# First sixteen weight units of each layer as bf16 copies on SyncE's queue, with 12 and 11 experts converted and the rows of a copy 256 bytes apart

## The chip, the cores and the metric

The kernel runs on the 8 cores of one Trainium2 chip. Every core computes 2048 of the 16384 tokens (and 128 tokens before them, which the causal parts need) through both layers, and holds all the weights in its own DRAM. The metric is the time of one execution on the device in microseconds (us), of the slowest core; the median over several runs is compared.

## The reference

```python
for l in range(DEPTH):                      # DEPTH = 2
    mix = hybrid_mixer(x, w_in[l], b_in[l], v_ln_g[l], v_ln_b[l], w_spatial[l], b_spatial[l],
                       conv_w[l], conv_b[l], gn_g[l], gn_b[l], w_out[l], b_out[l])
    x = layer_norm(DEEPNORM_ALPHA * x + mix, ln1_g[l], ln1_b[l])
    ffn = grouped_moe(x, w_router, router_bias, w_gate[l], w_up[l], w_down[l])
    x = layer_norm(DEEPNORM_ALPHA * x + ffn, ln2_g[l], ln2_b[l])
```

The mixer projects 1024 channels to 2048, gates half of them inside chunks of 128 positions, sends the other half through a causal convolution of width 31 with a norm over channels, and projects back to 1024. The router picks 2 of 16 experts for each token. An expert is `silu(t @ w_gate) * (t @ w_up)`, then `@ w_down`, with 1024 x 512 weights (twice) and 512 x 1024; each of the three is 2 MB in float32. All arrays are float32; the kernel multiplies in bf16.

## The kernel before

**Stages.** Each layer has a mixer stage and an expert stage. The mixer goes through 9 blocks (`BLK`: one tile of 128 tokens, then 8 of two tiles); in the profile of the kernel before it lasts about 50 us a block and fills TensorE. After each block the 128-token tiles of the result go to DRAM twice, as float32 (`x1d`) and as bf16 (`x1b`), and their router scores are worked out. Routing is done for groups of blocks (`GROUPS`); the last group is routed after the last block.

**The transition.** For every tile and choice GpSimd (POOL) scatters token numbers and gate values, 8 bytes a row, into the slot table `gd` in DRAM by an indirect DMA (`scatter_slots`, L1764). When all have landed, ScalarE (ACT) reads the table back (`gseg`, L1015), TensorE (PE) transposes it (L597, L598), VectorE (DVE) copies it to `tcol` and `gcol` (L1039), and POOL gathers the rows of the first experts from `x1b` by `tcol` (`gather`, L1775), three DMAs an expert. Between the routing and this step every engine reads the overflow flag from memory and branches past a fallback that isn't taken here.

**The expert stage.** For expert x: PE transposes the gathered rows (L608), does gate and up projections, transposes the rows of expert x + 1, and does the down projection. POOL gathers for expert x + 2, adds the results of expert x to `x1d` by indirect accumulating DMAs (`scatter_add`, L1787), and issues direct loads of units whose place has come free.

**Weights.** A unit is one of an expert's three matrices in bf16, 1 MB, in one of 16 places of an SBUF arena (`units`, unit u in place u % 16). Unit 3x is the gate matrix of the x-th expert, 3x + 1 up, 3x + 2 down. During the mixer the places hold the mixer's own weights (`wi` in 0 to 3, `wo` in 4 and 5) and its buffers (6 to 15). A unit comes in one of two ways:

- **direct**: POOL's queue reads the float32 matrix from DRAM and casts it into SBUF (`load_unit`, L1672). Before, these are experts 0, 1, 2, 3, 6, 9, 12 and 15 of the order.
- **staged**: during the mixer POOL's queue casts the float32 matrix into a bf16 copy in DRAM (`convert`, L1705), and in the expert stage SyncE's (SP's) queue loads the copy (`staged`, L1971). Before, these are the experts in `STAGED`, 8 a layer.

POOL issues three conversions a mixer block. In the last block (`last_step`) it takes ten direct loads, units 0 to 9, as the mixer's weights and buffers come free (`slot_free`), between its own work for the mixer; the last two, into places 4 and 5, stand between the two last groups' slot scatters:

```python
take_slot(l, 8)
take_slot(l, 9)
ln1_rstd(l, b, 0)
ln1_rstd(l, b, 1)
scatter_slots(l, GROUPS[-2])
take_slot(l, 4)
take_slot(l, 5)
scatter_slots(l, GROUPS[-1])
```

Units 10 and 11 are direct loads right behind the first two experts' gathers. SP loads `x`, stores `x1d` (L1946) and `x1b` (L1952) in the mixer, waits for the flag, branches, waits for all conversions (`S.wc`), and loads units 12 to 15, the next layer's parameters, and the other staged units as places come free.

**Queues.** POOL's DMAs all go through one software queue (q0 in the profile), SP's through q1, ACT's through q10. A queue is worked through in its order on each of the 16 DMA engines, which serve all of them.

## Time and profile before

| | us |
|---|---|
| median of 3 runs | 1869.04 (1865.19 to 1872.45) |
| the profiled execution: its own time | 1891.51 |
| its span, core 2 (the slowest of 1860.6 to 1889.9) | 1889.9 |
| mixer stage of layer 0 and of layer 1 in it | about 74 to 506, 987 to 1408 |
| from the last router scores to the first expert, layer 0 and 1 | 506 to 583, 1409 to 1490 |
| PE busy, of the span | 1301.1 (69%) |
| the 16 DMA engines' mean busy share, layer 0's mixer (74 to 424) and expert stage (611 to 965) | 0.66, 0.90 |

Times in the profile count from the span's start. A line of the timeline gives an instruction's start, its duration, engine, line and operation, and in brackets how long the engine sat idle before it and what ended that. The chain of waits is followed back from the last instruction; a piece of it that reads `DMA a<-b` is time in which the chain stood on that transfer. A queue's share is the time that its packets took, of 16 engines times the stretch, and may pass 100% in a short one.

### The profile page before, as it was taken

To read this page: it belongs to the slowest core of one execution; us is meant where nothing else is said; L and a number is where in the kernel's file an instruction comes from. 1 tells how busy PE (TensorE), PEld (TensorE's weight loads), DVE (VectorE), ACT (ScalarE), POOL (GpSimd) and SP (SyncE) were. 2 spreads that over 40 slices of the span, in tenths; PEclk is the share of its full clock that TensorE was granted. 3 is DMA by queue.
4 is the path that set the end of the run, shared out by engine and by line. 5 is a ranking of instruction groups with operands and counts; after the bars stand their busy time and mean duration, and the time that the engine had idled before them with its cause. 6 is when DMAs were issued, how large, how long until landed. Compare 5 with 4: busy or idle time off the path is not lost.

```text
span 1889.9 us, 28270 instructions; the slowest of 8 cores (1860.6 to 1889.9 us)
## 1 busy us (share of the span) xinstructions
PE 1301.1 (69%) x9554; PEld 927.6 (49%) x9554; DVE 816.3 (43%) x1870; ACT 524.1 (28%) x799; POOL 611.8 (32%) x722
## 2 busy tenths in 40 slices
PE   2888988998406576694829999799750576568840
PEld 2666766775304353463417677577630344345520
DVE  3636555455512121233265666666552122122228
ACT  0334333332002121231213333333310122123225
POOL 4222324223414342352223322423332333344321
PEclk8899998998657887897859999999965797798975
DMA  7996544846598988999745566585999899898666
GB/s 152 150 140 136 129 107 93 126 90 147 105 143 168 223 193 185 220 169 184 130 115 79 123 124 123 85 123 101 134 189 95 185 221 200 197 218 169 125 146 265
DMA packets 63807, 283.76 MB, mean 150 GB/s; under 512 B 16998, under 2 KB 17318, under 8 KB 48272
## 3 DMA queue, kind: packets, MB, share of 16 engines
q0 software_dynamic: 34560, 164.11, 55.6%
q1 hardware_dynamic: 27664, 112.98, 20.2%
q10 hardware_dynamic: 1408, 4.39, 0.7%
q8 instruction: 103, 1.69, 0.4%
q14 instruction: 72, 0.59, 0.1%
HBM read 334.58 MB, written 135.17 MB: 249 GB/s over the span
## 4 chain that ended last, share of the span: by engine, by line
PE 43%; DMA 25%; DVE 12%; issue 8%; POOL 5%; ACT 3%; another core or an unknown queue 2%; DVEq 1%; POOLq 0%; SPq 0%; ACTq 0%
PE ps L368 40%; DMA arena<-x1b,tcol 17%; DVE arena L1028 4%; DMA gd<-gab,idxs 4%; ACT arena L779 2%; DMA x1d<-arena,tcol 2%; PE ps L608 2%; DVE rsc L1036 1%; DVE arena L1036 1%; POOL arena L1775 1%; PE ps L499 1%; DMA lnp<-b_spatial 1%; ACT L779 1%; POOL gd L1764 1%
## 5 line engine op out<-in xcount | busy, mean ns | idle before, releaser
L368 PE MATMUL ps<-arena 128*128 128x256 bf16 (+4 forms) x7284 | 1087.7, 310 | 117.7 <-DVE arena L1028 46.2
L368 PEld LDWEIGHTS ps<-arena 128*128 128x128 bf16 x7284 | 715.5, 101 | 447.2 <-issue 176.7
L779 ACT ACTIVATE arena<-ps 128x384 f32<-128x384 f32 (+2 forms) x242 | 150.0, 625 | 581.7 <-PE ps L368 245.5
L1787 POOL DMA_INDIRECT x1d<-arena,tcol x96 | 152.2, 1586 | 414.0 <-ACT arena L779 349.9
L1036 DVE TENSOR_TENSOR arena<-arena,ps 128x384 bf16<-128x384 f32 x128 | 70.7, 554 | 260.7 <-PE ps L368 219.4
L608 PE MATMUL ps<-identb,arena 128*128 128x128 bf16 x768 | 65.4, 251 | 166.6 <-DMA arena<-x1b,tcol 166.2
L779 ACT ACTIVATE arena<-arena 128x1024 bf16<-128x1024 f32 (+2 forms) x115 | 119.5, 1047 | 184.8 <-DVE arena L1028 137.9
L1039 DVE COPY arena<-ps 128x1024 bf16<-128x1024 bf16 (+1 forms) x115 | 79.1, 688 | 199.1 <-PE ps L608 186.0
L779 ACT ACTIVATE arena<-ps,pcol 128x256 bf16<-128x256 f32 (+4 forms) x208 | 86.1, 461 | 276.5 <-PE ps L368 223.0
L608 PEld LDWEIGHTS ps<-identb,arena 128*128 128x128 bf16 x768 | 56.4, 113 | 176.1 <-issue 174.3
L1775 POOL DMA_INDIRECT arena<-x1b,tcol x96 | 100.1, 1042 | 117.1 <-DVE gcol L1039 88.6
L779 ACT ACTIVATE arena<-ps,gcol 128x512 f32<-128x512 f32 x128 | 85.8, 686 | 123.6 <-PE ps L368 85.5
L1028 DVE SCALAR_TENSOR_TENSOR arena<-ps,pcol,arena 128x256 bf16<-128x256 f32 (+4 forms) x140 | 59.8, 465 | 117.5 <-POOL arena L1661 60.6
L1668 POOL TENSOR_TENSOR l1r<-l1mv,mhalf 128x1 f32<-128x1 f32 x33 | 30.2, 915 | 237.1 <-DVE l1mv L1032 230.8
L779 ACT ACT_TABLE_LOAD x40 | 51.3, 1283 | 187.5 <-PE ps L608 148.1
L368 PE MATMUL ps<-wr,arena 128*128 128x16 f32 x528 | 74.7, 285 | 31.5 <-DVE arena L1039 31.1
L368 PEld LDWEIGHTS ps<-wr,arena 128*128 128x128 f32 x528 | 73.8, 224 | 35.7 <-issue 35.5
L1032 DVE TENSOR_SCALAR arena<-ps,gcol 128x512 f32<-128x512 f32 x64 | 47.7, 750 | 84.7 <-PE ps L368 72.2
L597 PE MATMUL ps<-ident,gseg 48*128 48x48 f32 x2 | 0.7, 325 | 117.0 <-DMA gseg<-gd 117.0
L1764 POOL DMA_INDIRECT gd<-gab,idxs x66 | 66.7, 1011 | 26.2 <-issue 18.8
L1028 DVE SCALAR_TENSOR_TENSOR arena<-arena,ps 128x1024 f32<-128x1024 f32 x33 | 40.3, 1220 | 73.5 <-PE ps L368 73.5
L1756 POOL TENSOR_TENSOR arena<-arena 128x256 bf16<-128x256 f32 (+1 forms) x68 | 43.2, 654 | 85.4 <-DVE arena L1028 83.7
(133 smaller groups left out, 1063.6 us busy)
## 6 DMA issues: line engine op xcount, KB each, us to landing
arena<-wst SPq DMA_DIRECT2D x48, 1024.0 KB, 16.4
x1d<-arena SPq DMA_DIRECT2D x33, 512.0 KB, 3.3
wst<-w_gate POOLq DMA_DIRECT2D x16, 1024.0 KB
wst<-w_up POOLq DMA_DIRECT2D x16, 1024.0 KB
wst<-w_down POOLq DMA_DIRECT2D x16, 1024.0 KB
arena<-w_up POOLq DMA_DIRECT2D x16, 1024.0 KB, 25.3
arena<-w_gate POOLq DMA_DIRECT2D x16, 1024.0 KB, 13.8
arena<-w_down POOLq DMA_DIRECT2D x16, 1024.0 KB, 35.6
```

The lines of the kernel that those rows point to most:

```text
L368: return e.matmul(out, lhsT, rhs, start=start, stop=stop)
L608: ins = e.transpose(pt[:, q, :], xit[slot][:, q * 128:(q + 1) * 128], identb[:, :])
L779: return e.activation(out=out, in_=in_, func=func, **kw)
L1028: return e.scalar_tensor_tensor(out=out, in0=in0, scalar=scalar, in1=in1, op0=op0, op1=op1)
L1032: return e.tensor_scalar(out=out, in0=in0, scalar1=s1, scalar2=None, op0=op0)
L1036: return e.tensor_tensor(out=out, in0=in0, in1=in1, op=op)
L1039: return e.tensor_copy(out=out, in_=in_)
L1668: return e.tensor_tensor(out=out, in0=in_, in1=mhalf[:, 0:k], op=ALU.pow)
L1756: e.tensor_tensor(out=yT[b % 2][:, h, 0:n], in0=stt_t[h % 2][:, 0:n], in1=guT[:, h, 0:n], op=ALU.mult).then_inc(S.xm, 1)
L1764: e.indirect_dma_start(out=gd[l], out_offset=bass.IndirectOffsetOnAxis(ap=idxs_a[l][:, icol(b) + j, h:h + 1], axis=0), in_=gab_a[l][:, 2 * ...
L1775: e.indirect_dma_start(out=xit[slot], out_offset=None, in_=x1b, in_offset=bass.IndirectOffsetOnAxis(ap=tcol[:, q:q + 1], axis=0), bounds_c ...
L1787: e.indirect_dma_start(out=x1d, out_offset=bass.IndirectOffsetOnAxis(ap=tcol[:, q:q + 1], axis=0), in_=yot[slot], in_offset=None, bounds_c ...
```

## The change

It has five parts. `DIRECT` replaces `STAGED`: 12 experts of layer 0 and 11 of layer 1 are converted, and experts 6, 9, 12, 15 (layer 0) and 6, 8, 10, 12, 14 (layer 1) stay direct. Units 0 to 9 (`HEAD`) are loaded by SP's queue before the flag, once all conversions have landed, and units 10 to 15 after it. The stores of `x1d` and `x1b` in the last block are issued by ACT (`xb_out`). A row of a copy is 4224 bf16 elements long, of which 4096 are used, so rows no longer touch. POOL spreads the 36 and 33 conversions over blocks 0 to 7 and 1 to 7 (`convert_some`), and its last step issues no loads.

```diff
-STAGED = (4, 5, 7, 8, 10, 11, 13, 14)
+DIRECT = ((6, 9, 12, 15), (6, 8, 10, 12, 14))
...
-    wst = [[nc.dram_tensor("wst%d_%d" % (l, u), [128, 4096], BF16).ap() for u in range(3 * len(STAGED))] for l in LAYERS]
+    wst = [[nc.dram_tensor("wst%d_%d" % (l, u), [128, 4224], BF16).ap()[:, 0:4096] for u in range(3 * (NE - len(DIRECT[l])))] for l in LAYERS]
...
+        HEAD = (1, 0, 3, 6, 7, 8, 9, 2, 4, 5)
...
+            def xb_out(l, b, j):
+                i = tile_no(b, j)
+                slot, val = xb_at(l, b, j)
+                w.wait_ge(S.n1, N_T[l, b, j])
+                e.dma_start(out=x1d[i * 128:(i + 1) * 128, :], in_=xt_[i % NXT]).then_inc(S.xs[i % NXT], 16)
+                xb_cast(l, b, j)
+                w.wait_ge(S.xb, N_T[l, b, j])
+                e.dma_start(out=x1b[i * 128:(i + 1) * 128, :], in_=xbt[slot]).then_inc(S.xbs[slot], 16)
+
             def last_step(l):
...
-                xb_cast(l, b - 2, 1)
+                xb_out(l, b - 2, 1)
...
+            def convert_some(l, b, part):
+
+                k = 3 * (b - l) + part
+                for n in range(len(STN[l]) * k // (24 - 3 * l), len(STN[l]) * (k + 1) // (24 - 3 * l)):
+                    convert(l, n)
...
-                convert(l, 3 * (b - l))
+                convert_some(l, b, 0)
...
-                if l > 0:
-                    for k in range(21, 24):
-                        convert(l, k)
-                take_slot(l, 1)
-                take_slot(l, 0)
...
                 scatter_slots(l, GROUPS[-2])
-                take_slot(l, 4)
-                take_slot(l, 5)
                 scatter_slots(l, GROUPS[-1])
...
                 gather(l, 0)
                 gather(l, 1)
-                load_unit(l, 10)
-                load_unit(l, 11)
...
-                for b in range(NBLK):
+                for b in range(NBLK - 1):
                     step(l, b)
...
-                b = NBLK - 1
-                for (b2, j) in ((b - 1, 1), (b, 0), (b, 1)):
-                    x1_store(l, b2, j)
-                    xb_store(l, b2, j)
+                w.wait_ge(S.wc, 16 * sum(len(STN[q]) for q in range(l + 1)))
+                for u in HEAD:
+                    slot_free(w, l, u)
+                    staged(l, u)
                 w.wait_ge(S.flag, l + 1)
...
-                w.wait_ge(S.wc, 16 * len(STN) * (l + 1))
-                for u in range(12, 16):
-                    staged(l, u)
+                mixed(w, l)
+                for u in range(10, NU):
+                    if u in STN[l]:
+                        staged(l, u)
```

On POOL, at the end of layer 0's last mixer block, this stood in a row (`arena<-w_gate` and its like are direct loads of units, `gd<-gab,idxs` the slot scatters, `l1r` a step of the layer norm):

```order
L1661 TENSOR_SCALAR arena<-arena,pcol 128x256 x4
L1672 DMA arena<-w_gate 128x4096
L1672 DMA arena<-w_up 128x4096
L1756 TENSOR_TENSOR arena<-arena 128x256 x4
L1672 DMA arena<-w_down 128x4096 x2
L1672 DMA arena<-w_gate 128x4096
L1668 TENSOR_TENSOR l1r<-l1mv,mhalf 128x1 x2
L1764 DMA gd<-gab,idxs 6144x2 x16
L1672 DMA arena<-w_up 128x4096
L1672 DMA arena<-w_down 128x4096
L1764 DMA gd<-gab,idxs 6144x2 x8
```

And this stands there now, up to the read of the flag:

```order
L1673 TENSOR_SCALAR arena<-arena,pcol 128x256 x4
L1774 TENSOR_TENSOR arena<-arena 128x256 x4
L1680 TENSOR_TENSOR l1r<-l1mv,mhalf 128x1 x2
L1782 DMA gd<-gab,idxs 6144x2 x24
L1900 TENSOR_LOAD flag
```

The loads are gone from POOL's queue, and the 24 last slot scatters follow one another.

On SP, the last stores of layer 0's mixer (block 7's) are now followed by the ten loads of the copies ahead of the flag (`arena<-wst_1` is the load of unit 1's copy):

```order
L1945 DMA x1d<-arena 128x1024
L1951 DMA x1b<-arena 128x1024
L1970 DMA arena<-wst_1 128x4096
L1970 DMA arena<-wst_0 128x4096
L1970 DMA arena<-wst_3 128x4096
L1970 DMA arena<-wst_6 128x4096
L1970 DMA arena<-wst_7 128x4096
L1970 DMA arena<-wst_8 128x4096
L1970 DMA arena<-wst_9 128x4096
L1970 DMA arena<-wst_2 128x4096
L1970 DMA arena<-wst_4 128x4096
L1970 DMA arena<-wst_5 128x4096
L2035 TENSOR_LOAD flag
```

Where these ten stand, five pairs of stores stood before; they are on ACT now.

On POOL, the conversions of layer 0's block 0 stood so among the mixer's work (the shape is the one in which the DMA instruction carries the copy):

```order
L1705 DMA wst_0<-w_gate 32x16384
L1668 TENSOR_TENSOR vr<-vr,mhalf 128x4
L1705 DMA wst_1<-w_up 32x16384
L1756 TENSOR_TENSOR arena<-arena 128x128 x4
L1705 DMA wst_2<-w_down 32x16384
```

and stand so now:

```order
L1717 DMA wst_0<-w_gate 128x4096
L1680 TENSOR_TENSOR vr<-vr,mhalf 128x4
L1717 DMA wst_1<-w_up 128x4096
L1717 DMA wst_2<-w_down 128x4096
L1774 TENSOR_TENSOR arena<-arena 128x128 x4
L1717 DMA wst_3<-w_gate 128x4096
```

There is one more in this block, and each goes in 128 rows of 4096 elements in place of 32 rows of 16384: rows that lie apart can't be joined.

## Rows read from the trace of the kernel before

**Rows 1.** The slowest core, and the page's queues: packets, MB, share of 16 engines
```profile
core 2: 1889.9 us, clock 0.837
...
q0 software_dynamic: 34560, 164.11, 55.6%
q1 hardware_dynamic: 27664, 112.98, 20.2%
```

**Rows 2.** The page's chain of waits, share of the span by line
```profile
PE ps L368 40%; DMA arena<-x1b,tcol 17%; DVE arena L1028 4%; DMA gd<-gab,idxs 4%; ACT arena L779 2%; DMA x1d<-arena,tcol 2%; PE ps L608 2%; DVE rsc L1036 1%; DVE arena L1036 1%; POOL arena L1775 1%; PE ps L499 1%; DMA lnp<-b_spatial 1%; ACT L779 1%; POOL gd L1764 1%
```

**Rows 3.** The chain in order of time: start us, us, what
```profile
531.26 31.70 DMA gd<-gab,idxs
563.03 9.34 DMA gseg<-gd
...
622.09 45.76 DMA arena<-x1b,tcol
...
1433.17 40.45 DMA gd<-gab,idxs
1473.68 5.48 DMA gseg<-gd
```

**Rows 4.** Timeline of POOL and SP, layer 0's transition
```profile
517.79 0.60 POOL L1672 DMA_DIRECT2D arena<-w_up  x1
518.37 0.60 POOL L1672 DMA_DIRECT2D arena<-w_down  x1
522.22 1.03 POOL L1764 DMA_INDIRECT gd<-gab,idxs  x1 [3.25 <-DVE gab L1036]
...
534.91 1.77 SPq L1971 DMA_DIRECT2D arena<-wst  x4
```

**Rows 5.** Timeline of DVE and SP at the transitions
```profile
573.06 0.21 DVE L1039 CAST tcol<-ps 128x48 int32<-128x48 f32 x1 [29.30 <-PE ps L598]
...
1423.66 0.15 DVE L1032 TENSOR_SCALAR flag<-flagf 128x1 int32<-128x1 f32 x1
...
1443.29 1.82 SPq L1971 DMA_DIRECT2D arena<-wst  x4
```

**Rows 6.** Queues from 505 to 510 us (first row) and from 545 to 550 us
```profile
q0 software_dynamic: 128, 0.00, 2.1%
...
q1 hardware_dynamic: 86, 0.66, 73.2%
q0 software_dynamic: 84, 0.00, 1.3%
```

**Rows 7.** DMA issues from 55 to 115 us, KB, us to landing; DVE's wait for it
```profile
lnp<-ln_b SPq DMA_DIRECT2D x1, 512.0 KB, 51.4
...
DVE arena L1028 <- DMA lnp<-ln_b: 8.9, 1, 8.9
```

**Rows 8.** Queues from 40 to 45 us (direct loads) and from 80 to 85 us (conversions)
```profile
q0 software_dynamic: 107, 0.88, 97.0%
...
q0 software_dynamic: 16, 0.52, 95.8%
q1 hardware_dynamic: 14, 0.06, 9.9%
```

**Rows 9.** Stretches: us, PE, PEld, DVE, ACT, POOL busy (x), PEclk, DMA share, GB/s
```profile
74.00:424.00 350.00, 317.54 (x2471) 241.33 (x2471) 180.97 (x502) 130.58 (x190) 103.27 (x157) 0.95 0.66 118
...
611.00:965.00 354.00, 232.28 (x1542) 146.83 (x1540) 100.49 (x147) 80.26 (x129) 121.67 (x100) 0.82 0.90 183
1518.00:1828.00 310.00, 224.26 (x1525) 142.60 (x1523) 71.15 (x113) 80.33 (x129) 114.80 (x92) 0.86 0.85 176
```

**Rows 10.** PE's timeline in layer 0's expert stage, at expert 4's rows
```profile
666.80 1.01 PE L608 MATMUL ps<-identb,arena 128*128 128x128 bf16 x8 [18.83 <-DMA arena<-x1b,tcol]
```

More of the change, by code:

```diff
@@ L292, in usrc @@
             return (wg_d, wu_d, wd_d)[m][l, ORDER[e_]]
-        STN = {u: n for n, u in enumerate(u for u in range(3 * NE) if u // 3 in STAGED)}
+        STN = [num(u for u in range(3 * NE) if u // 3 not in DIRECT[l]) for l in LAYERS]
+        HEAD = (1, 0, 3, 6, 7, 8, 9, 2, 4, 5)
+        ST_ORDER = [(l, u) for l in LAYERS for u in HEAD + tuple(u for u in range(10, 3 * NE) if u in STN[l])]
+        ST_N = {key: n for n, key in enumerate(ST_ORDER)}
         USES = {}
@@ L304, in build_program @@
         for key, slot in USES.items():
-            if key[0] != "u" or key[2] not in STN:
+            if key[0] != "u" or key[2] not in STN[key[1]]:
                 per[slot] += 16
@@ L310, in un @@
             if key not in UN_N:
-                n = STN[key[2]] + len(STN) * key[1]
+                n = ST_N[key[1], key[2]]
                 return S.us[n % NUS], 16 * (n // NUS + 1)
@@ L917, in last_step @@
                 gelu_v(l, b, 1)
-                xb_cast(l, b - 1, 0)
+                xb_out(l, b - 1, 0)
                 square(l, b, 1)
@@ L925, in last_step @@
                 gn_tanh(l, b)
-                xb_cast(l, b - 1, 1)
+                xb_out(l, b - 1, 1)
                 r_copy(l, b - 1, 1, 2)
                 r_copy(l, b, 0, 2)
-                xb_cast(l, b, 0)
+                xb_out(l, b, 0)
                 r_copy(l, b, 1, 0)
-                xb_cast(l, b, 1)
+                xb_out(l, b, 1)
                 r_exp(l, GROUPS[-1])
@@ L1703, in convert @@
             def convert(l, k):
-                u = [u for u in STN if STN[u] == k][0]
+                u = [u for u in STN[l] if STN[l][u] == k + 1][0]
                 e.dma_start(out=wst[l][k].rearrange("p (a b) -> p a b", a=2),
                             in_=usrc(l, u).rearrange("p (a b) -> p a b", a=2)).then_inc(S.wc, 16)
+            def convert_some(l, b, part):
+                k = 3 * (b - l) + part
+                for n in range(len(STN[l]) * k // (24 - 3 * l), len(STN[l]) * (k + 1) // (24 - 3 * l)):
+                    convert(l, n)
             def gate_affine(l, b, cc):
@@ L1810, in step @@
                         ln2_rstd(b + 1, j)
-                convert(l, 3 * (b - l) + 1)
+                convert_some(l, b, 1)
                 if p1:
@@ L1814, in step @@
                 gate_mix(l, b)
-                convert(l, 3 * (b - l) + 2)
+                convert_some(l, b, 2)
                 for g in GRP[l]:
@@ L1818, in step @@
                         scatter_slots(l, g)
-            def take_slot(l, s_):
-                slot_free(w, l, s_)
-                load_unit(l, s_)
             def last_step(l):
@@ L1837, in last_step @@
                 v_rstd(l, b, 1)
-                take_slot(l, 3)
                 ln1_rstd(l, b - 1, 1)
                 gn_affine(l, b)
-                take_slot(l, 6)
-                take_slot(l, 7)
                 gate_mix(l, b)
-                take_slot(l, 2)
-                take_slot(l, 8)
-                take_slot(l, 9)
                 ln1_rstd(l, b, 0)
@@ L1867, in take_unit @@
                 if u < 3 * NE:
-                    if u // 3 not in STAGED:
+                    if u // 3 in DIRECT[l]:
                         unit_free(w, l, u - NU)
@@ L1970, in staged @@
                     w.wait_ge(s_, n - 16)
-                e.dma_start(out=units[u % NU], in_=wst[l][STN[u]]).then_inc(s_, 16)
+                e.dma_start(out=units[u % NU], in_=wst[l][STN[l][u] - 1]).then_inc(s_, 16)
             def fallback(l):
@@ L2047, in sp_program @@
                     ln_load(l2b_bc, l2b_d[1], S.lnl2)
-                for u in STN:
+                for u in STN[l]:
                     if u >= NU:
```

## The prediction

> **What bounds the kernel now.** I read the cores first: core 2 is the slowest with 1889.9 us [rows 1], in step with the others, so one core's trace will do. The profiled execution took 1891.5 us and the median of the runs is 1869.0, 1.2% less; my terms are differences of some tens of us and are taken from the median unscaled.
>
> The chain of waits comes next. PE's matmuls hold 40% of it, which no part of this change touches. The second entry is the gathers of `x1b` with 17%, and the slot scatters have 4% [rows 2]. Both are small indirect DMAs on POOL's queue. The chain in order of time shows where: 31.7 us on the last slot scatter in layer 0 and 40.5 us in layer 1, each followed by the read of the table, 9.3 and 5.5 us, and then single gathers of up to 45.8 us [rows 3]. A transfer of 8-byte rows isn't that long by itself. From 505 to 510 us, with nothing ahead in the queue, POOL's scatters moved 128 packets at 2.1% of the engines [rows 6]: the queue kept pace with POOL, which issues one each 1.3 us. What stands ahead of the last eight is seen on POOL's timeline: two direct loads at 517.8 and 518.4, then the scatters from 522.2 on [rows 4]. The last scatter is issued at 531.3 and is over at 563.0 [rows 3], behind these loads and then beside four staged loads from 534.9 on [rows 4]. From 545 to 550 us the two queues moved 84 and 86 packets [rows 6]: one 8-byte packet for each 8 KB packet of SP's queue.
>
> The stretches say which stage has room. In layer 0's mixer (74 to 424) PE is busy 317.5 of 350 us and the DMA share is 0.66; in the expert stages PE is busy 232 of 354 and 224 of 310 us with a DMA share of 0.90 and 0.85 [rows 9]. So the mixer is PE's, the transitions are a chain of latencies in one queue, and the expert stage is mostly the DMA engines'.
>
> **The change part by part.**
>
> *Units 0 to 9 off POOL's queue (transitions).* In layer 0 the last group's scatters are ready at 522.2 as before, since DVE sets that [rows 4]. With nothing ahead of them they should be over 2 us after the last is issued, at 534. ACT reads the table once it is past its own branch; its time isn't shown, the nearest row is SP's first DMA behind the same branch at 534.9 [rows 4], so I take 537 for the read, in place of 563.0. That is 26 us. Against it, SP now issues six staged loads where four stood, and the first gathers run beside them; I take 4 us for it (three gathers among 8 KB packets). Layer 0: **-22**. In layer 1 the flag is written at 1423.7 and SP is behind its branch at 1443.3, 19.6 us later, while layer 0 took 13 [rows 5, 4]; its engines were full of loads then. I take the middle, 1440, for the read in place of 1473.7: 34 us, less 4 because the read itself will take layer 0's 9.3 us rather than 5.5 [rows 3], less 4 for the gathers. Layer 1: **-26**. Low end of both: the scatters keep a tail of 10 us that isn't the loads' doing, which leaves 12 and 16. High end: 26 and 34.
>
> *Narrower rows of the copies (start).* In layer 0 the load of `ln1_b`, issued at 58 us, lands 51.4 us later, and DVE waits 8.9 us for it at the end [rows 7]. In this stretch POOL's queue carries conversions: 16 packets for 0.52 MB, thus 32 KB each, against 107 for 0.88 MB of direct loads, 8 KB each [rows 8]. The engines take one packet of each queue in turn (84 against 86, above), so a 4 KB packet of SP waits behind 32 KB each time. With 8 KB packets the load needs a fraction of its 51 us and DVE's wait goes: **-9**, between 0 and -9.
>
> *More conversions (mixers).* From rows 8 a unit (1.05 MB) costs all 16 engines 5 x 0.97 x 1.05 / 0.88 = 5.8 us as a direct load and 5 x 0.958 x 1.05 / 0.52 = 9.7 us as a conversion in 32 KB packets. What it costs in 8 KB packets no row shows; I take 6 to 7, as it is now shaped like a direct load, and keep 5.8 and 9.7 as ends. Layer 0 has 12 more, 70 to 116 us of the engines. The mixer leaves 0.34 x 350 = 119 us free [rows 9], and the 24 old conversions become cheaper too. Their cover is PE's work; `x` is loaded a block (50 us) ahead. In layer 1, too, 33 stand in the blocks where 21 did (the last 3 stood in the last block). **0**, between -5 and +30. Behind the last conversion SP waits before the ten loads: 10 x 3.5 us (q1: 20.2% of 1889.9 us for 113 MB [rows 1], 3.4 us a MB) = 35 us. The places come free from 424 to 491, the experts need them at 550: hidden, with 50 us to spare. POOL's own work in the last block waits for DVE and PE at every step, so the ten issues of 0.6 us that leave it give nothing. ACT's ten stores cost 0.3 us each in gaps of ACT: 0.
>
> The Trainium skill ("DMA: Bandwidth & Descriptors", section on latency and other measured facts) has a pitch between rows that was padded by 192 bytes and stayed slow, and advises padding by some KiB. By that rule 256 bytes would give the DRAM side nothing, the start term would be 0, and the sum -40. The trace speaks for the other reading, as the shape of the packets changes and not only the addresses.
>
> *Units 10 and 11, and the direct experts (expert stages).* Two direct loads leave POOL's queue ahead of the third gather. PE's wait for expert 4's rows, 18.8 us [rows 10], should fall by 2 x 5.8. But the engines are nearly full for the whole stage [rows 9], and layer 0's later loads are the same twelve: what the first wait gives I expect the next to take back. Layer 0: **0**, low end -12. Layer 1 has 15 direct loads behind unit 16 where 12 stood: +3 x 5.8 - 3 x 3.5 = +7, and each stands ahead of gathers: **+8**, between -10 and +18.
>
> Sum: -9 - 22 - 26 + 0 + 0 + 8 = **-49**, so 1820 us.
>
> **The rivals.**
>
> *More is given (chance 0.20).* The expert stages keep what the first wait gives, and layer 1 doesn't pay for its extra direct expert: -9 - 26 - 34 - 12 - 10 = -91, 1778 us. For it: the waits for rows come in cycles of three experts, and a shorter first one moves all. Against it: DMA share of 0.90.
>
> *The transfers only change places (0.15).* The Trainium skill (the same page, section "Issuing engines are not separate DMA queues") says that all issuing engines' DMAs share the same 16 engines, and that issuing from another one only saves issue time. As a mechanism of this kernel: 21 more units are converted and then loaded, where they were loaded directly, and the second transfer of each adds 21 x 3.5 = 73 us of the engines; if the expert stage is bound by them throughout, the 22 and 26 us come back as longer waits for rows, and only the start and idle engine time are won: about 1855 us. For it: rows 9. Against it: the scatters' 31.7 us is their place in a queue [rows 3, 6].
>
> *Conversions become the bound (0.07).* The slower side: a conversion in 8 KB packets, beside SP's traffic, costs more than 12.5 us, so that 36 of them from 47 us on reach past 497, when the slot scatters are issued into the same queue. At 14 us they end at 551: the table is read at 560 as before, the ten loads come 35 us behind, and PE waits some 20 us for units; layer 1 (33 x 14 from 1000) gives nothing, and its mixer's loads of `x` come late. With a few us a block for these: 1890 us. Against it: 9.7 us even in the worst row.
>
> *The change does little (0.05).* The scatters' tail is a matter of the branch and of DRAM, and `ln1_b` is as late as before: 1865 us.
>
> **How the numbers follow.** The forecast has 0.53, the rivals 0.20, 0.15, 0.07 and 0.05. The forecast's own bounds are 1869 - 9 - 26 - 34 + 0 = 1800 and 1869 - 12 - 16 + 18 = 1859, and most of its chance lies from 1805 to 1845. The range leaves out the slower rival, the one of no effect and the far end of the first: 1784 to 1857. A measurement of this kernel can tell about 0.5% (9 us) from no change. Faster by more than that: the forecast nearly whole, the first rival and most of the second, 0.86. Within it: 0.07. Slower: 0.07.
>
> **What would show it.** In the new profile: the table's read at about 537 less 9 in layer 0 (flag to read 13 to 17 us in both layers), no DVE wait for `ln1_b`, conversions of 8 KB packets, the ten loads landed before the flag, the mixer's blocks as long as now, and the waits for gathered rows still there, in layer 1 every two experts rather than three. I am wrong if the expert stages get longer by what the transitions lose, if a wait for a unit (`arena<-wst`) appears on PE, or if the mixer's blocks take over 52 us.

## The result, and the profile after the change

The changed kernel takes 1916.7 us (median of 5 runs, 1915.3 to 1969.7), the kernel before took 1872.5 us on the same chip. Two of the five executions, 1953.9 and 1969.7 us, ran with a lower granted clock on some of the cores and are left out of the ratios here and below. The ratio is 1.022 with a 95% interval of 1.016 to 1.028: **slower**, by 41 us by the ratio (0.022 x 1869), where 49 us less were forecast. The interval lies wholly above 1; whether the loss is more than 2% it leaves open.

The page of the changed kernel, its execution of 1915.9 us: the span, the three DMA queues that carry data (packets, MB, share of 16 engines) and the chain by line.

```profile
span 1914.3 us, 28268 instructions; the slowest of 8 cores (1888.1 to 1914.3 us)
...
q0 software_dynamic: 39168, 164.11, 60.8%
q1 hardware_dynamic: 27808, 127.14, 22.7%
q10 hardware_dynamic: 4288, 12.26, 2.2%
...
PE ps L371 29%; DMA arena<-x1b,tcol 15%; DMA arena<-x1d 9%; DVE arena L1040 5%; ACT arena L782 3%; DMA x1d<-arena,tcol 2%; PE ps L611 2%; DVE rsc L1048 1%; DVE arena L1048 1%; DMA lnp<-b_spatial 1%; DMA gd<-gab,idxs 1%; ACT L782 1%; PE ps L502 1%; POOL x1d L1805 1%
```

Against [rows 1, 2] the slot scatters went from 4% to 1% of the chain, as meant. But PE's matmuls fell from 40% to 29%, and a new entry stands third: `arena<-x1d` with 9%, the loads of the mixer's input in layer 1. q0 moves the same 164 MB in a larger share.

The chain of the changed kernel in order of time (start us, us, what), its long steps:

```profile
232.72 19.90 another core or an unknown queue
...
290.30 26.64 another core or an unknown queue
...
353.71 30.23 another core or an unknown queue
...
574.26 11.80 DMA gd<-gab,idxs
586.13 7.29 DMA gseg<-gd
...
648.11 42.77 DMA arena<-x1b,tcol
...
1076.42 39.75 DMA arena<-x1d
...
1131.15 47.90 DMA arena<-x1d
...
1488.53 9.55 DMA gd<-gab,idxs
1498.15 6.88 DMA gseg<-gd
```

The last scatter takes 11.8 and 9.6 us where it took 31.7 and 40.5 [rows 3]. In exchange each mixer has steps of 20 to 48 us that were not there.

To see where the time is, I cut each core's trace at the same marks: the write of `flag` (end of a layer's mixer), the write of `tcol` (the expert lists are known), SP's first load of `x1d` for layer 1, and ACT's last loads of `x1d`. Lengths in us, each the median over the 8 cores of one profiled execution:

| | mixer L0 | transition | experts | mixer L1 | transition | experts | end | span |
|---|---|---|---|---|---|---|---|---|
| before | 528.5 | 44.1 | 379.0 | 468.8 | 51.3 | 339.5 | 62.2 | 1871.9 |
| after | 559.1 | 31.7 | 378.3 | 496.2 | 29.9 | 344.6 | 62.4 | 1904.6 |

(Medians of parts don't add up to the median span exactly.) The transitions gave 12 + 21 = 34 us, on the slowest cores more (51.4 to 29.3 us and 56.1 to 26.6 us, from `flag` to `tcol`). The mixers took 31 + 27 = 58 us back. The marks on the slowest core, by tile (duration min/median/max in ns, first and last start in us):

```profile
L1044 DVE TENSOR_SCALAR flag<-flagf x2: 146/146/147, 564.8 to 1479.1; 128x1 int32<-128x1 f32 x2
...
L1051 DVE CAST tcol<-ps x2: 207/208/208, 594.1 to 1505.7; 128x48 int32<-128x48 f32 x2
```

In [rows 5] they stand at 573.1 (`tcol`, layer 0) and 1423.7 (`flag`, layer 1). The transition itself, on POOL's timeline of the changed kernel (start, us, instruction, and in brackets the idle time before it and what ended it):

```profile
565.31 0.97 POOL L1782 DMA_INDIRECT gd<-gab,idxs  x1 [6.63 <-DVE gab L1048]
...
574.26 0.97 POOL L1782 DMA_INDIRECT gd<-gab,idxs  x1 [0.30 <-issue]
595.13 1.07 POOL L1793 DMA_INDIRECT arena<-x1b,tcol  x1 [19.90 <-DVE gcol L1051]
```

No load stands ahead of the scatters, and 19.9 us after the last issue the first gather leaves. The step of the forecast on the transitions held. What it has no term for is that all of this starts 43 us later than in [rows 4] (565.3 against 522.2).

So I read the mixer. First the stretch of [rows 9] again (us, PE, PEld, DVE, ACT, POOL busy, PEclk, DMA share, GB/s), changed kernel:

```profile
74.00:424.00 350.00, 290.78 (x2219) 221.99 (x2236) 163.84 (x474) 115.34 (x170) 101.32 (x152) 0.92 1.01 133
```

PE gets through 2219 matmuls in 350 us where it got through 2471, and the DMA share is 1.01 where it was 0.66. There is no free time of the DMA engines left. The DMA view of this stretch tells who has it (queue: packets, MB, share; then issues: KB each, median us from issue to landing). First before:

```profile
q0 software_dynamic: 1432, 24.13, 49.3%
q1 hardware_dynamic: 5431, 16.65, 16.0%
...
x1d<-arena SPq DMA_DIRECT2D x13, 512.0 KB, 3.2
arena<-x SPq DMA_DIRECT2D x11, 512.0 KB, 6.1
```

and after:

```profile
q0 software_dynamic: 4744, 32.26, 83.3%
q1 hardware_dynamic: 4531, 13.96, 16.9%
...
x1d<-arena SPq DMA_DIRECT2D x11, 512.0 KB, 45.1
arena<-x SPq DMA_DIRECT2D x11, 512.0 KB, 51.4
```

A load of `x` lands 51.4 us after its issue, not 6.1. Its bytes are the same. And a conversion isn't 6 to 7 us: 0.833 x 350 us / 32.26 MB x 1.05 MB = **9.5 us** of all 16 engines; before it was 0.493 x 350 / 24.13 x 1.05 = 7.5 us, in the 32 KB packets. Five us of the same stretch, from 260 to 265, while a load of `x` is under way:

```profile
q0 software_dynamic: 73, 0.47, 85.0%
q1 hardware_dynamic: 75, 0.15, 8.7%
...
arena<-x SPq DMA_DIRECT2D x1, 512.0 KB, 53.1
```

73 packets of one queue, 75 of the other: the alternation of [rows 6], but now the packets in between belong to conversions, and there is always one. Over the whole 350 us the counts are as even, 4744 to 4531. From this the mixer's pace can be put in packets. SP moves 24 packets for each engine and tile of 128 rows (8 each for the load of `x`, the store of `x1d` and that of `x1b`; 128 packets on 16 engines). In 350 us each engine served 4531 / 16 = 283 packets of q1, one per 1.24 us. A tile thus takes 24 x 1.24 = 30 us of turns, a block of two tiles 60 us. PE needs some 50. (The packets were counted in a mixer that already ran at this pace, so the sum doesn't show by itself that the queue sets it; the waits below and experiment 7 do.) SP's stores of `x1d` have the same pace: six intervals between 218.7 and 405.6 us make 31 us a tile; before, five intervals between 171.0 and 300.6 made 26. The Trainium skill ("DMA: Bandwidth & Descriptors", section "Queues, rings and completion order") says that an engine goes round the queues that have work, a whole packet at a time; the 73 and 75 packets agree.

Who pays is on ACT's timeline, on one line of it,

```profile
252.71 1.06 ACT L782 ACTIVATE arena<-arena 128x1024 bf16<-128x1024 f32 x1 [19.98 <-DMA arena<-x]
```

which is the cast of `x` ahead of PE's transposes, and in the waits of the changed kernel from 74 to 1420 us (us in total, times, longest):

```profile
ACT arena L782 <- DMA arena<-x: 114.4, 6, 30.3
...
DVE l2st L1235 <- DMA arena<-x1d: 55.3, 4, 21.3
```

The same view of the kernel before has 4.1 us of the first, once, and nothing of the second. The "unknown queue" steps of the chain are this wait: one runs from 232.7 for 19.9 us and ends when the cast at 252.7 starts. PE was busy 291 of the 350 us where it was busy 318, and its granted clock reads 0.92 of full speed there, not 0.95 [rows 9].

A load of 51.4 us is not long because of its own 8 packets an engine: 8 x 1.24 us are 10 us. It stands behind SP's other transfers in the same queue, and its issue waits too: before SP loads `x` into one of the eight buffers it waits until the store of `x1d` from that buffer has landed. SP's timeline has such a pair:

```profile
218.65 0.32 SPq L1945 DMA_DIRECT2D x1d<-arena  x1
...
263.88 0.33 SPq L1940 DMA_DIRECT2D arena<-x  x1
```

This store took 45.1 us to land, the load is issued at that moment and takes 53.1 us, and at 317.0 us ACT's cast ends a wait of 26.7 us for it. In the kernel before, a store took 3.2 and a load 6.1 us (medians).

### The profile page after: what moved, and what is told of

It is laid out like the page before. It is cut to its first block, busy times and chain, and to the rows that moved or that the text cites. A ratio compares the mean times of both kernels' runs of the same rounds, so it can differ in the third digit from the quotient of the medians.

```text
span 1914.3 us, 28268 instructions; the slowest of 8 cores (1888.1 to 1914.3 us)
## 1 busy us (share of the span) xinstructions
PE 1306.4 (68%) x9482; PEld 938.5 (49%) x9560; DVE 816.0 (43%) x1870; ACT 522.1 (27%) x799; POOL 618.8 (32%) x722
## 4 chain that ended last, share of the span: by engine, by line
PE 33%; DMA 29%; DVE 13%; issue 10%; another core or an unknown queue 6%; POOL 5%; ACT 4%; DVEq 1%; POOLq 0%; SPq 0%; ACTq 0%
PE ps L371 29%; DMA arena<-x1b,tcol 15%; DMA arena<-x1d 9%; DVE arena L1040 5%; ACT arena L782 3%; DMA x1d<-arena,tcol 2%; PE ps L611 2%; DVE rsc L1048 1%; DVE arena L1048 1%; DMA lnp<-b_spatial 1%; DMA gd<-gab,idxs 1%; ACT L782 1%; PE ps L502 1%; POOL x1d L1805 1%
## 5 line engine op out<-in xcount | busy, mean ns | idle before, releaser
L371 PE MATMUL ps<-arena 128*128 128x256 bf16 (+4 forms) x7214 | 1073.8, 309 | 122.1 <-DVE arena L1040 42.9
L371 PEld LDWEIGHTS ps<-arena 128*128 128x128 bf16 x7292 | 717.5, 101 | 444.9 <-issue 171.0
L1805 POOL DMA_INDIRECT x1d<-arena,tcol x96 | 152.4, 1588 | 403.8 <-ACT arena L782 341.1
L611 PE MATMUL ps<-identb,arena 128*128 128x128 bf16 x768 | 66.1, 255 | 161.8 <-DMA arena<-x1b,tcol 161.7
L1680 POOL TENSOR_TENSOR l1r<-l1mv,mhalf 128x1 f32<-128x1 f32 x33 | 31.4, 953 | 231.8 <-DVE l1mv L1044 225.4
L395 PE MATMUL ps<-identb,arena 128*128 128x128 bf16 x272 | 25.7, 267 | 101.1 <-ACT arena L782 101.0
L371 PEld LDWEIGHTS ps<-wr,arena 128*128 128x128 f32 x528 | 75.7, 228 | 35.6 <-issue 35.3
L782 ACT ACT_TABLE_LOAD x40 | 51.3, 1283 | 148.7 <-issue 57.3
L1680 POOL TENSOR_TENSOR l2r<-l2mv,mhalf 128x1 f32<-128x1 f32 x33 | 29.3, 888 | 158.4 <-DVE l2mv L1044 121.4
## 6 DMA issues: line engine op xcount, KB each, us to landing
arena<-w_up POOLq DMA_DIRECT2D x9, 1024.0 KB, 26.7
```

What stands on the lines that cost most here:

```text
L371: return e.matmul(out, lhsT, rhs, start=start, stop=stop)
L611: ins = e.transpose(pt[:, q, :], xit[slot][:, q * 128:(q + 1) * 128], identb[:, :])
L782: return e.activation(out=out, in_=in_, func=func, **kw)
L1680: return e.tensor_tensor(out=out, in0=in_, in1=mhalf[:, 0:k], op=ALU.pow)
L1805: e.indirect_dma_start(out=x1d, out_offset=bass.IndirectOffsetOnAxis(ap=tcol[:, q:q + 1], axis=0), in_=yot[slot], in_offset=None, bounds_c ...
```

## The experiments

All ratios are against the kernel before, run on the same chip. Its median there was 1863.0 us for the first four, 1880.8 for the next four and 1884.3 for the last two.

My theory after the result: the number of conversions in the mixer is the cause. The rivals: the order of the loads, the new rows of the copies (packets of 8 KB that take more turns), and a conversion being dear whatever the number.

**1. The changed kernel with rows that touch.** It puts the shape of the packets back, and nothing else:

```diff
-    wst = [[nc.dram_tensor("wst%d_%d" % (l, u), [128, 4224], BF16).ap()[:, 0:4096] for u in range(3 * (NE - len(DIRECT[l])))] for l in LAYERS]
+    wst = [[nc.dram_tensor("wst%d_%d" % (l, u), [128, 4096], BF16).ap() for u in range(3 * (NE - len(DIRECT[l])))] for l in LAYERS]
```

> The changed kernel with rows of the copies that touch (128 x 4096, so that a conversion goes in 32 KB packets again). Theory N (number): 12 more conversions a layer keep POOL's queue full through the mixer, and SP's loads of x get one packet for each of its packets; the form matters little or makes it worse, since a small packet of SP then waits behind 32 KB: mixers as long as in the changed kernel or longer, 1905 to 1960 us. Theory F (form): a conversion in 8 KB packets costs the engines 9.5 us where one in 32 KB packets cost 7.5, and that filled them: mixers' DMA share falls from 1.0 to about 0.85, blocks of 50 us, 1820 to 1860 us.

1.0417 [1.0359, 1.0476]: worse than the change. Its mixers take 585.0 and 501.7 us. The DMA view of 74 to 424 us:

```profile
q0 software_dynamic: 1750, 31.14, 78.7%
q1 hardware_dynamic: 4405, 13.71, 16.3%
...
arena<-x SPq DMA_DIRECT2D x11, 512.0 KB, 42.6
```

A conversion costs about what it did, 0.787 x 350 / 31.14 x 1.05 = 9.3 us, and the mixer of layer 0 is 26 us longer. DVE's wait for `ln1_b` is back too, 7.6 us. So the rows that lie apart are a gain, and the loss lies elsewhere. (1750 against 4405 packets isn't one for one over the stretch. Shorter windows tell why: from 290 to 310 us both queues moved 96 packets, and from 350 to 360, with nearly nothing of POOL's, SP's moved 803 to its 14. So the counts are even with 32 KB packets too where both queues are busy, as far as these windows show, and SP catches up in POOL's gaps.)

**2. The kernel before with rows that lie apart**, the same edit the other way.

> The kernel before with rows of the copies 256 bytes apart, nothing else. Theory N: no harm, the wait for ln1_b (8.9 us) goes: 1855 to 1875 us, DMA share of layer 0's mixer below 0.75. Theory F: 24 conversions at 9.5 us in place of 7.5 add 48 us of the engines in each mixer, DMA share 0.8 or more, loads of x land in 10 us or more in place of 6.1, and the time rises to 1875 to 1895 us.

0.9958 [0.9924, 0.9991], 8 us less at the ratio. The first mixer is 515.4 us against 528.5, and there is no wait for `ln1_b` where it was 8.9 us [rows 7]. In the stretch a load of `x` still lands in 5.2 us; a conversion takes 0.601 x 350 / 25.48 x 1.05 = 8.7 us. This is the start term of the forecast by itself.

**3. The changed kernel with eight experts converted**, so 24 conversions a layer as before, and twelve more units as direct loads in the expert stage:

```diff
-DIRECT = ((6, 9, 12, 15), (6, 8, 10, 12, 14))
+DIRECT = ((6, 7, 9, 10, 11, 12, 14, 15), (6, 7, 9, 10, 11, 12, 14, 15))
```

> The changed kernel with 8 experts converted in each layer (0 to 5, 8 and 13) as before, so 24 conversions a mixer; units 0 to 15 still come as copies on SP's queue and 8 experts are direct. Theory N: the mixers are back at 50 us a block and DMA share 0.75, the transitions keep their gain of 15 and 23 us, the expert stages pay for 4 more direct experts behind POOL's gathers (10 to 30 us in all): 1835 to 1870 us. Theory F: the mixers are still slower than before (24 x 9.5 us is dearer than 24 x 7.5), 1870 to 1900 us.

1.0126 [1.0059, 1.0194]. The mixers are whole again, 517.4 and 468.6 us, and the transitions stay short, 32.4 and 32.3 us. Its stretch from 74 to 424 us:

```profile
74.00:424.00 350.00, 316.63 (x2518) 243.40 (x2516) 182.07 (x504) 131.46 (x191) 104.75 (x157) 0.97 0.75 122
```

PE is back at 2518 matmuls, with the first sixteen units still loaded as copies. The order of the loads is cleared, and the number of conversions is what it takes. But the expert stages are 28 and 33 us longer than in experiment 2 (401.9 and 367.2 us against 373.7 and 334.5), where 10 to 30 in all were expected. In them twelve direct loads stand where experiment 2 loads copies, 2.5 us each; by the prediction's prices a direct load takes 5.8 - 3.5 = 2.3 us more of the engines. This is the choice that the change faced: a unit costs time as a conversion in a mixer that has no room for it, or as a direct load, dearer than a copy's, in an expert stage that is nearly full.

**4. The kernel before with twelve more conversions**, into buffers that nothing reads:

```diff
+            def convert_more(l, b, part):
+                k = 3 * (b - l) + part
+                n = 24 - 3 * l
+                for x in range(12 * k // n, 12 * (k + 1) // n):
+                    e.dma_start(out=wsx[l][x].rearrange("p (a b) -> p a b", a=2),
+                                in_=usrc(l, x).rearrange("p (a b) -> p a b", a=2)).then_inc(S.wx, 16)
```

> The kernel before with 12 more conversions in each layer's mixer, at the places where the changed kernel has its second one, into copies that nobody reads (32 KB packets; all outputs stay). Theory N: the mixers lengthen by 35 us or more each, DMA share near 1.0: 1930 us or more. Theory F: in 32 KB packets the mixer carries 36 conversions: DMA share 0.85 to 0.9, 1870 to 1890 us.

1.0532 [1.0473, 1.0591]. One suspected cost alone, added to a kernel that has no other part of the change, makes the mixers 583.4 and 504.2 us long: experiment 1's within 3 us. The load of `x` takes 41.8 us (6.1 before), and its transitions stay at 40.8 and 59.7 us. Against the kernel before that is 55 + 35 = 90 us for 24 conversions in 32 KB packets; the changed kernel's mixers, with 21 more in 8 KB packets, lose 44 + 28 = 72 us against experiment 2.

**5. Four units instead of sixteen.** Experiment 2 with only units 4, 5, 10 and 11 converted in addition: 28 conversions a layer. They are the loads that stood ahead of the last scatters and of the third gather; SP brings 4 and 5 before its branch, and 10 and 11 with its other loads behind it. As in the change, the conversions end with block 7, so the three that layer 1 had in its last block are gone from there.

```diff
+EARLY = (4, 5, 10, 11)
...
-                take_slot(l, 4)
-                take_slot(l, 5)
...
-                load_unit(l, 10)
-                load_unit(l, 11)
...
+                w.wait_ge(S.wc, 16 * len(STN) * (l + 1))
+                for u in (4, 5):
+                    slot_free(w, l, u)
+                    staged(l, u)
...
-                for u in range(12, 16):
+                for u in range(10, 16):
```

> The kernel before with rows apart (1854.9 us) and four single units more as copies: units 4 and 5 (loaded by SP's queue ahead of the flag, once their place is free) and 10 and 11 (behind the flag), so 28 conversions a layer, all in blocks 0 to 7; the other direct loads stay where they were. Theory N with the queue's place (the transitions' gain comes from the two loads ahead of the last scatters and needs no more than these units): transitions shorter by 6 and 15 us as in the changed kernel, mixers at 28 x 8.7 us of conversions still below a DMA share of 0.9 and not longer, expert stages as before: 1825 to 1845 us. The rival (any conversion above 24 costs the mixer its share of the 44 us that 12 cost): mixers 15 us longer each, 1855 to 1880 us.

0.9850 [0.9833, 0.9866]. The transitions are 31.4 and 30.9 us, the whole gain of the change, and the mixers 517.0 and 472.9 us, nearly none of its price. Its stretch from 74 to 424 us:

```profile
q0 software_dynamic: 4307, 29.13, 72.2%
...
arena<-x SPq DMA_DIRECT2D x11, 512.0 KB, 25.6
```

The median load of `x` takes 25.6 us, five times as long as in experiment 2, and costs next to nothing. The median hides two regimes: of the loads whose landing the trace gives, those issued from 148 to 220 us took 35 to 42 us, those from 249 us on 5 to 16. With 28 conversions POOL's queue starts out full and then runs empty between its conversions; in the changed kernel the loads take 40 us at 147 us, 50 to 56 from 169 to 328, and 42 to 51 after that: its backlog lasts.

**6. The changed kernel with ten experts converted**, 30 conversions a layer, `DIRECT` of six experts: (6, 7, 9, 11, 13, 15).

> The changed kernel with 10 experts converted in each layer, 30 conversions a mixer, between the 24 (mixer of layer 0 517 us, of layer 1 469 us to the flag, medians over the cores) and the changed kernel's 36 and 33 (559 and 496 us). If the loss comes from POOL's queue being full without a gap, there is a threshold where conversions and SP's traffic fill the engines: 30 x 9 us + 56 us = 326 of 350 us, still below it, so mixers of 517 to 528 and 469 to 478 us. If each conversion costs its share, 538 and 483 us. Expert stages between 378 and 402 us. Time 1875 to 1895 us.

1.0006 [0.9968, 1.0044]. Mixers 525.6 and 476.1 us, from 74 to 424 us:

```profile
q0 software_dynamic: 4499, 30.45, 79.5%
...
arena<-x SPq DMA_DIRECT2D x11, 512.0 KB, 40.5
```

With 24, 28, 30 and 36 conversions in layer 0 the mixer takes 517, 517, 526 and 559 us, and in layer 1 with 24, 28, 30 and 33 it takes 469, 473, 476 and 496 us. The first four cost at most 4 us, the next two 3 to 9 us, the last three to six 20 to 33 us. That is a cover that runs out, not a price per conversion. With 30, too, the loads of `x` issued from 167 to 232 us took 43 to 54 us, and from 263 on 4 to 30.

**7. The changed kernel with the stores on ACT.** All 36 and 33 conversions stay; the stores of `x1d` and `x1b` leave SP's queue in every block. ACT issues them through `xb_out`, which it has for the last block, where it cast `x1b` alone:

```diff
                 if p2j1:
-                    xb_cast(l, b - 2, 1)
+                    xb_out(l, b - 2, 1)
...
-                if p2j1:
-                    x1_store(l, b - 2, 1)
-                    xb_store(l, b - 2, 1)
...
-                if p1:
-                    x1_store(l, b - 1, 0)
-                    xb_store(l, b - 1, 0)
```

> The changed kernel with the stores of x1d and x1b issued by ACT in all blocks (xb_out), so that SP's queue carries only the loads of x in the mixer. Theory of turns (each engine takes one packet of every queue in turn, so that SP's 384 packets a tile wait behind as many of POOL's): two hardware queues get two turns for POOL's one, the loads of x land in some 20 us in place of 51, the mixer of layer 0 comes down from 559 to 535 us or less, and the conversions end later. Theory of capacity (the engines' time is used up, whoever gets it): the mixer stays within 550 to 560 us, since the ten loads wait for the conversions anyway. Time 1880 to 1900 us by the first, 1905 to 1925 us by the second.

0.9932 [0.9900, 0.9964], against 1.022 for the change: 2.8% for no byte less. The mixers are 515.1 and 468.1 us, as short as in experiment 2. The DMA view of 74 to 424 us:

```profile
q0 software_dynamic: 4569, 31.00, 82.2%
q1 hardware_dynamic: 1856, 6.75, 10.3%
q10 hardware_dynamic: 3484, 9.55, 8.4%
...
x1d<-arena ACTq DMA_DIRECT2D x13, 512.0 KB, 19.8
arena<-x SPq DMA_DIRECT2D x9, 512.0 KB, 20.0
```

and the stretch itself:

```profile
74.00:424.00 350.00, 324.74 (x2549) 247.52 (x2547) 182.19 (x505) 133.60 (x193) 110.37 (x168) 0.96 1.02 136
```

The engines are as full as with the change (1.02, 136 GB/s, against 1.01 and 133), but the two hardware queues together get 5340 packets through to POOL's 4569; alone, SP's got 4531 to its 4744. At 350 x 16 / 5340 = 1.05 us a packet a tile takes 25 us, PE's own pace. ACT doesn't wait for a load of `x` once from 74 to 1420 us, where it waited 114.4 us. What lacked was SP's turns, not the engines' bytes. One reserve: the edit also takes the stores' own waits out of SP's program, so that SP can issue its loads earlier. A load still waits for the store from its buffer, but that lands in 19.8 us, not 45.1. The shorter landings are the queues' part; how much of the gain is the earlier issue the edit doesn't separate. The price is that the conversions end later: SP's ten loads behind them are issued at 492.3 us against 476.5, and layer 0's transition takes 42.5 us again, against 31.7.

The Trainium skill (the same page, section "Issuing engines are not separate DMA queues") says that the engines' DMAs share the same 16 and interleave whoever issues them, and that issuing on several only saves issue time. The first half agrees: the share and the GB/s hardly moved. The second doesn't hold here: a DMA issue takes SP 0.3 us, and the mixer of layer 0 is 44 us shorter, the kernel at 0.993 and not 1.022.

**8. The place of two loads alone.** Experiment 2 with units 4 and 5 issued behind the last scatters instead of ahead, no conversion more:

```diff
                 scatter_slots(l, GROUPS[-2])
+                scatter_slots(l, GROUPS[-1])
                 take_slot(l, 4)
                 take_slot(l, 5)
-                scatter_slots(l, GROUPS[-1])
```

> The kernel before with rows apart and the direct loads of units 4 and 5 moved on POOL behind the last group's slot scatters; no conversion more. If the place in POOL's queue alone holds the scatters up, the stretch from the flag to tcol falls from 39 and 47 us to 30 to 33 us in both layers, and the time to 1830 to 1845 us. If the scatters' tail is of another kind (the branch, DRAM), nothing changes: 1850 to 1860 us.

0.9890 [0.9865, 0.9916]. The transitions are 37.6 and 39.9 us against experiment 2's 38.7 and 46.9: of what experiment 5 gives, 7.3 and 16.0 us, the place of these two loads is 1 and 7, short of the 30 to 33 us for the transition that were expected. The rest isn't separated: in experiment 5 the two loads are off POOL's queue altogether, and layer 1's last three conversions no longer stand in the last block. Units 10 and 11 can't be it as direct loads, since POOL issues them behind gathers that need `tcol`.

**9 and 10. Experiments 5 and 6 with the stores on ACT.**

> e5_four_units (28 conversions, units 4, 5, 10 and 11 as copies) with all stores of the mixer on ACT, as in e7. By the theory of turns e5's mixers still pay 2 and 4 us for SP's x loads (25.6 us to land); with two hardware queues they come down to 515 and 468 us, transitions (31 us) and expert stages as in e5: ratio to the kernel before 0.980 to 0.985 where e5 had 0.985. If e5's mixers were at PE's pace already, nothing changes beyond 0.2%.

> The changed kernel with 10 experts converted (as e6) and all stores of the mixer on ACT (as e7). Theory of turns: mixers 515 and 468 us in place of e6's 526 and 476; the conversions land before the places come free, so the transition of layer 0 is 31 to 35 us where e7 had 42; expert stages of e6 (384 and 347 us): 15 to 20 us less than e6, ratio to the kernel before 0.990 to 0.993. If e6's mixer loss is the engines' time and not turns, it stays at 1.000.

0.9804 [0.9762, 0.9846] and 0.9911 [0.9874, 0.9948]. Ten experts gain 1% by it, since their mixer was short of turns: 518.1 and 470.1 us against 525.6 and 476.1. With 28 conversions there was little to gain: 515 and 468 us were expected of the mixers, and 518.8 and 472.2 were measured, as long as in experiment 5, and the intervals of 5 and 9 overlap. Experiment 9 has the lowest ratio measured, **2.0% below the kernel before**, with experiment 5 at 1.5% the simpler one.

The stage lengths of all of them, as in the table above:

| | ratio | conversions L0, L1 | mixer L0 | transition | experts | mixer L1 | transition | experts |
|---|---|---|---|---|---|---|---|---|
| before | 1 | 24, 24 | 528.5 | 44.1 | 379.0 | 468.8 | 51.3 | 339.5 |
| after | 1.022 | 36, 33 | 559.1 | 31.7 | 378.3 | 496.2 | 29.9 | 344.6 |
| 1 rows touch | 1.042 | 36, 33 | 585.0 | 32.1 | 371.6 | 501.7 | 32.3 | 343.2 |
| 2 rows apart | 0.996 | 24, 24 | 515.4 | 38.7 | 373.7 | 468.2 | 46.9 | 334.5 |
| 3 eight experts | 1.013 | 24, 24 | 517.4 | 32.4 | 401.9 | 468.6 | 32.3 | 367.2 |
| 4 twelve more | 1.053 | 36, 36 | 583.4 | 40.8 | 373.5 | 504.2 | 59.7 | 331.1 |
| 5 four units | 0.985 | 28, 28 | 517.0 | 31.4 | 376.5 | 472.9 | 30.9 | 340.8 |
| 6 ten experts | 1.001 | 30, 30 | 525.6 | 35.4 | 383.9 | 476.1 | 34.2 | 346.5 |
| 7 stores on ACT | 0.993 | 36, 33 | 515.1 | 42.5 | 380.7 | 468.1 | 31.2 | 348.7 |
| 8 scatters first | 0.989 | 24, 24 | 515.6 | 37.6 | 380.3 | 467.9 | 39.9 | 344.7 |
| 9 = 5 and 7 | 0.980 | 28, 28 | 518.8 | 28.0 | 378.9 | 472.2 | 34.7 | 341.1 |
| 10 = 6 and 7 | 0.991 | 30, 30 | 518.1 | 35.6 | 387.2 | 470.1 | 37.5 | 349.8 |

## Why the prediction was wrong

The sum had one step that failed, and it was larger than all the others together: **"More conversions (mixers): 0"**.

| term | forecast | measured (medians over cores) |
|---|---|---|
| start, narrower rows | -9 | -13 in the first mixer (experiment 2), -8 by its ratio |
| transition, layer 0 | -22 | -12; slowest core -22 |
| more conversions (mixers) | 0 (-5 to +30) | +44 and +28 (against experiment 2) |
| expert stage, layer 0 | 0 | -1 |
| transition, layer 1 | -26 | -21; slowest core -29.5 |
| expert stage, layer 1 | +8 | +5 |
| sum | -49 | +33 in the median span, +44 in the medians of the runs |

The mixers' step went wrong in three places. And its own upper end of +30 went into no bound: the slow bound of 1859 us is added up without it.

*The price.* I took 6 to 7 us for a conversion in 8 KB packets, since it is "shaped like a direct load". It is 8.7 us where the engines have room (experiment 2) and 9.5 where they don't (9.7 in experiment 7), at the upper end of 9.7 that I kept only for the range. The narrower packets don't make the conversion cheaper; they only let others in between. And the old 24 got dearer by it, not cheaper: 36 x 8.7 - 24 x 7.5 = 133 us, where I set 70 to 116. I also set it against the wrong room, as the 119 free us are those of 350 us, and the conversions run over some 430 (47 to 476). In the 350 us themselves 31 conversions ran where 23 did (32.26 and 24.13 MB), and 31 x 8.7 - 23 x 7.5 = 97 us: by the average it still fits.

*The room.* 119 us of free engine time over 350 us is an average. I compared it with the sum of the work and read "it fits". Experiment 7 says that it did fit, with mixers of 515 and 468 us at a share of 1.02, once SP's queue no longer carried the stores. At a share near 1 POOL's queue is never empty, and a transfer of another queue then waits out one of POOL's packets at each of its own. At 24 conversions the queue still had gaps, in which SP's packets went through back to back (6.1 us for 8 packets an engine).

*The cover.* "`x` is loaded a block ahead" is a cover of 50 us. I named it and didn't ask what the load costs with POOL's queue always full, though [rows 6] had the alternation and [rows 7] the size: a 512 KB load of 51.4 us beside conversions, in this very kernel. I used both for the terms that gain, and not for this one. Nor is the cover 50 us for the load alone, as the load is issued only when the store from its buffer has landed: 45.1 + 53.1 us in the pair above. The loss sets in between 30 and 36 conversions because up to 30 the loads come back to 4 to 30 us within the mixer, and with 36 they don't (experiments 5 and 6). The text named what would show it, "if the mixer's blocks take over 52 us": by SP's stores they take 62.

The rival "conversions become the bound" had the right sign and the wrong threshold. It decides, I wrote, from 12.5 us each, when they delay the slot scatters; they cost 9.5, and the harm came on the way, by the loads of `x` that the rival mentions last. Its layer 1 was off too: the transition did give 21 us there.

What held: the transitions gained once no load stood ahead of the scatters in POOL's queue (11.8 us in place of 31.7), and experiment 5 gets it whole with four units, though which of its edits gives what is not separated; `ln1_b`'s wait went with the rows, and experiment 1 brings it back; the ten loads were hidden, though layer 0's first was issued only at 476.5 us, as it had to wait for the conversions. The expert stages stayed within 6 us of the kernel before. As for the pitch of rows, on which the Trainium skill ("DMA: Bandwidth & Descriptors", section on latency and other measured facts) was weighed: experiment 2 gives 0.4% with 256 bytes, where I had the rule give nothing. The slow cases of the Trainium skill (the same section) have rows 2 MiB and more apart. The copies' rows are 8 KB apart, so the two don't contradict each other. What changed in the traces is the packets, from 32 to 8 KB; no run here varied the pitch further.

"The transfers only change places" doesn't describe what happened either, as the expert stages didn't get longer by what the transitions lost. Yet experiment 3 shows its kernel of truth: a unit that is loaded directly in the expert stage, where a copy was loaded, costs 2.5 us there.

Open stays: why the execution profiled of the kernel before is 528.5 us to the first flag, 13 us above experiment 2, where the runs' ratio gives 8; why experiment 8 has longer expert stages than experiment 2 (380.3 and 344.7 us against 373.7 and 334.5) and still a lower ratio, on another chip; and how much of experiment 7 is the earlier issue.

## What to carry to other kernels

Free engine time in a stretch is no cover by itself. Ask, for each transfer on another queue that the stretch waits for, what it costs when the queue that you fill has no gap. As an estimate from these runs that is (one packet of yours plus one of its own) times its packets and those of all that stands ahead of it in its own queue: 8 of its own gave 10 us here, and 51.4 were measured. Add what its issue waits for, as a store from the same buffer, and compare the sum with how far ahead the data is needed. Move the few transfers that stand ahead of a chain of latencies, not all that can be moved: four units gave the transitions what sixteen gave. And where a queue is full for good reason, a latency-critical stream gains from a second hardware queue, though not a byte moves faster.

## What the runs showed of the hardware

- A 512 KB load of 128 rows, in a queue that carried stores too, took 5.2 to 6.1 us (medians) beside a conversion queue at 49 to 60% of the engines, 25.6 at 72.2%, 40.5 at 79.5% and 51.4 at 83.3%: nothing for the first ten points of share, 45 us for the next 23. At 72.2% single loads took 35 to 42 us while the conversion queue had a backlog and 5 to 16 later, when it had gaps.
- With both queues busy the packets of two queues came out even, whatever their lengths: 73 to 75 in 5 us with conversions in 8 KB packets, 96 to 96 in 20 us with 32 KB (experiment 1, 290 to 310 us).
- Two hardware queues beside one software queue got 5340 packets in 350 us where one got 4531, at the same total share; the load fell from 51.4 to 20.0 us.
- A conversion of f32 rows in DRAM to 1.05 MB of bf16 in DRAM cost 7.5 us of the 16 engines in 32 KB packets with room, 8.7 in 8 KB packets with room, and 9.3 to 9.7 in either with none; a direct load of the same unit cost 5.8 [rows 8].
- 8-byte scatters with no load ahead of them in their queue still took 9.6 to 11.8 us from the last issue to the end, where I had expected 2.
